# First loads in pieces on two queues, sum of squares and rotary angles on VectorE, constant matmuls ahead of the first product

### What is the reference?

```python
def rms_norm(x, g):
    y = x * lax.rsqrt(jnp.mean(x * x, axis=-1, keepdims=True) + 1e-6)
    return y * g

h = rms_norm(x, g_mix)
proj = h @ w_in                  # GLA q, k, v, r, gate code; attention q, k, v
log_a = log_sigmoid(ga_low @ w_gla_gate_up + b_gla_gate) / 16
oa = gated linear attention, 4 heads, chunks of 64
qb, kb = partial_rope(qb, positions), partial_rope(kb, positions)
         # ang = positions * inv_freq, then cos(ang) and sin(ang)
ob = dilated window attention, 8 heads, three patterns
x = x + concat(oa, ob) @ w_out
x = x + peer(rms_norm(x, g_peer))     # 8 heads x 16 experts of 16384, rows gathered
x = x + (p @ w_ple_proj) * sigmoid(rms_norm(x, g_ple) @ w_ple_gate)
return rms_norm(x, g_final)
```

### Which lines change?

The first tile of x is loaded in two halves, each with its own semaphore; the first weight chunk is loaded in three slices (k = 0, k = 1 and 2, k = 3 to 7) in place of two, the first of them issued by ScalarE's queue. The square of the first tile is made by VectorE straight into the sum; the other squares stay on ScalarE, and VectorE adds them. The range reduction of the rotary angles moves from GpSimd to VectorE, with each multiply and subtract in one instruction. TensorE makes 13 products of a 128x128 tile of ones with itself before it waits for the first operands. Some semaphores are shared between stages.

```diff
@@ -335,14 +335,17 @@
                  "pT_done pT_ready mixed mixed_read o_done o_summed o_ready cat_done catT_hi "
                  "catT_lo out_done projected x_scaled x_turned hT_hi hT_lo summed rstd").split()
         m = {n: sem(f"m_{n}") for n in names}
-        x_in = [sem(f"m_x_in{k}") for k in range(KD)]
-        first_in = [sem(f"m_first_in{i}") for i in range(2)]
+        x_in = s["x_in"]
+        first_in = [sem(f"m_first_in{i}") for i in range(3)]
+        half_in = sem("m_half_in")
 
         k_swapped = [sem(f"m_k_swapped{i}") for i in range(2)]
 
-        FIRST_PARTS = (slice(0, 2), slice(2, KD))
+        FIRST_PARTS = (slice(0, 1), slice(1, 3), slice(3, KD))
 
         half_seq = SEQ // 2
+        WARM = 13
+        FIRST_AFTER = (0, 2, 3)
         X_PIECES = [(0, slice(0, half_seq)), (0, slice(half_seq, SEQ)), *((k, slice(0, SEQ)) for k in range(1, KD))]
 
 
@@ -378,14 +381,23 @@
                     W.left["T", t] = (m["unit_done"], plain[u])
         W.used.update({C_OUT + c: (m["out_done"], c + 1) for c in range(D // CW)})
 
+        def load_first(queue, i):
+
+            ks = FIRST_PARTS[i]
+            queue.dma_start(W.raw(C_GK)[:, ks, :], W.src(C_GK).rearrange("p (k c) -> p k c", k=KD)[:, ks, :])\
+                .then_inc(first_in[i], 16)
+
+        def wait_x(eng, i):
+
+            eng.wait_ge(half_in if i == 0 else x_in[X_PIECES[i][0]], 16)
+
         def sync(sp):
-            sp.dma_start(gT[:], a["g_mixT"]).then_inc(m["g_in"], 16)
-            for k in range(KD):
-                sp.dma_start(big_raw[:, KD + k, :], a["xT"][:, k, :]).then_inc(x_in[k], 16)
-                if k < 2:
-                    ks = FIRST_PARTS[k]
-                    sp.dma_start(W.raw(C_GK)[:, ks, :], W.src(C_GK).rearrange("p (k c) -> p k c", k=KD)[:, ks, :])\
-                        .then_inc(first_in[k], 16)
+            for i, (k, tokens) in enumerate(X_PIECES):
+                sp.dma_start(big_raw[:, KD + k, tokens], a["xT"][:, k, tokens]).then_inc(half_in if i == 0 else x_in[k], 16)
+                if i == 0:
+                    sp.dma_start(gT[:], a["g_mixT"]).then_inc(m["g_in"], 16)
+                if k in (1, 2):
+                    load_first(nc.sync, k)
             sp.dma_start(ident[:], a["ident"]).then_inc(m["const_in"], 16)
             W.load(sp, 1)
             sp.dma_start(pos_i[:, 0:KEYTOK], a["positions"].partition_broadcast(P)).then_inc(m["pos_in"], 16)
@@ -437,7 +449,7 @@
                 W.load(sp, n)
 
             sp.wait_ge(*W.left["T", OWN])
-            sp.dma_start(keys, a["keysT"]).then_inc(s["keys_in"], 16)
+            sp.dma_start(keys, a["keysT"]).then_inc(x_in[3], 16)
             for n in range(C_WQ + 4, C_GATE + 2):
                 W.load(sp, n)
 
@@ -446,25 +458,6 @@
             G.memset(ones[:], 1.0).then_inc(m["ones"], 1)
             G.memset(a_place[:], 1.0).then_inc(m["ones"], 1)
             steps = Steps(pool, m["pool"])
-            for k in range(KD):
-                pool.wait_ge(m["x_sq"], k + 2)
-                if k == 0:
-                    G.tensor_copy(sq_sum, sq[0]).then_inc(m["sq_used"], 1)
-                else:
-                    pool.wait_ge(m["sq_used"], k)
-                    G.tensor_tensor(sq_sum, sq_sum, sq[k % 2], ALU.add).then_inc(m["sq_used"], 1)
-
-            pool.wait_ge(m["pos_in"], 64)
-            steps(G.tensor_copy(angle[:, 0:KEYTOK + 1], pos_i[:, 0:KEYTOK + 1]))
-            G.tensor_scalar(turns[:, KEYTOK:ANGLES], freq_row[:], angle[:, KEYTOK:KEYTOK + 1], None, ALU.mult)
-            steps(G.tensor_scalar(angle[:, 0:KEYTOK], angle[:, 0:KEYTOK], freq[:, 0:1], None, ALU.mult))
-            steps(G.tensor_copy(angle[:, KEYTOK:ANGLES], turns[:, KEYTOK:ANGLES]))
-            steps(G.tensor_scalar(turns, angle, 0.15915494309189535, 12582912.0, ALU.mult, ALU.add))
-            steps(G.tensor_scalar(turns, turns, 12582912.0, None, ALU.subtract))
-            for part in (6.28125, 1.93500518798828125e-3, 3.0199159819567529e-7):
-                steps(G.tensor_scalar(sin_all[:], turns, part, None, ALU.mult))
-                steps(G.tensor_tensor(angle, angle, sin_all[:], ALU.subtract))
-            G.tensor_scalar(angle, angle, 3.1415925, -3.1415925, ALU.min, ALU.max).then_inc(m["rotary_ready"], 1)
 
             pool.wait_ge(m["sin_ready"], 2)
             steps(G.tensor_tensor(cos_all[:], cos_all[:], cos_all[:], ALU.mult))
@@ -495,18 +488,20 @@
                 A(W.part(C_GK, 0)[:, ks, :], W.raw(C_GK)[:, ks, :], ACT.Copy).then_inc(m["first_hi"], 1)
 
 
+            load_first(nc.scalar, 0)
             act.wait_ge(m["ones"], 1)
             A(o_t[:, 0:1], ones[:, 0:1], ACT.Copy)
             act.wait_ge(m["g_in"], 16)
             for i, (k, tokens) in enumerate(X_PIECES):
-                act.wait_ge(x_in[k], 16)
+                wait_x(act, i)
                 raw = big_raw[:, KD + k, tokens]
                 A(big[:, k, tokens], raw, ACT.Copy, scale=gT[:, k:k + 1]).then_inc(m["x_hi"], 1)
-                if k >= 2:
-                    act.wait_ge(m["sq_used"], k - 1)
-                A(sq[k % 2][:, tokens], raw, ACT.Square).then_inc(m["x_sq"], 1)
-                if i in (0, 2):
-                    first_hi(i // 2)
+                if k >= 3:
+                    act.wait_ge(m["sq_used"], k - 2)
+                if k:
+                    A(sq[k % 2], raw, ACT.Square).then_inc(m["x_sq"], 1)
+                if i in FIRST_AFTER:
+                    first_hi(FIRST_AFTER.index(i))
             W.hi(act, 1)
             W.hi(act, 2)
             for t in range(NT):
@@ -677,15 +672,35 @@
 
             dve.wait_ge(m["g_in"], 16)
             for i, (k, tokens) in enumerate(X_PIECES):
+                if k == 0:
+                    wait_x(dve, i)
+                    raw = big_raw[:, KD, tokens]
+                    steps(TT(sq_sum[:, tokens], raw, raw, ALU.mult))
+                else:
+                    dve.wait_ge(m["x_sq"], k)
                 dve.wait_ge(m["x_hi"], i + 1)
-                dve.wait_ge(m["x_sq"], i + 1)
                 V.scalar_tensor_tensor(out=big[:, KD + k, tokens], in0=big_raw[:, KD + k, tokens],
                                        scalar=gT[:, k:k + 1], in1=big[:, k, tokens].bitcast(F32),
                                        op0=ALU.mult, op1=ALU.subtract).then_inc(m["x_lo"], 1)
-                if i in (0, 2):
-                    first_lo(i // 2)
+                if i in FIRST_AFTER:
+                    first_lo(FIRST_AFTER.index(i))
+                if k:
+                    if k > 1:
+                        dve.wait_ge(m["sq_used"], k - 1)
+                    TT(sq_sum, sq_sum, sq[k % 2], ALU.add).then_inc(m["sq_used"], 1)
             W.lo(dve, 1)
             W.lo(dve, 2)
+
+            dve.wait_ge(m["pos_in"], 64)
+            steps(V.tensor_copy(angle[:, 0:KEYTOK + 1], pos_i[:, 0:KEYTOK + 1]))
+            TS(turns[:, KEYTOK:ANGLES], freq_row[:], angle[:, KEYTOK:KEYTOK + 1], None, ALU.mult)
+            steps(TS(angle[:, 0:KEYTOK], angle[:, 0:KEYTOK], freq[:, 0:1], None, ALU.mult))
+            steps(V.tensor_copy(angle[:, KEYTOK:ANGLES], turns[:, KEYTOK:ANGLES]))
+            steps(TS(turns, angle, 0.15915494309189535, 12582912.0, ALU.mult, ALU.add))
+            steps(TS(turns, turns, 12582912.0, None, ALU.subtract))
+            for part in (6.28125, 1.93500518798828125e-3, 3.0199159819567529e-7):
+                steps(V.scalar_tensor_tensor(out=angle, in0=turns, scalar=-part, in1=angle, op0=ALU.mult, op1=ALU.add))
+            TS(angle, angle, 3.1415925, -3.1415925, ALU.min, ALU.max).then_inc(m["rotary_ready"], 1)
 
             dve.wait_ge(m["stat_sum"], 1)
             steps(TS(stat_v, ps[:, 7, 0:NT], 1.0 / D, EPS, ALU.mult, ALU.add))
@@ -928,9 +943,13 @@
                 return last
 
 
+
+            pe.wait_ge(m["ones"], 1)
+            for i in range(WARM):
+                mm(ps[:, 7, 0:P], ones[:], ones[:], start=True, stop=True)
             for k in range(KD):
-                if k in (0, 2):
-                    pe.wait_ge(m["first_lo"], k // 2 + 1)
+                if k in (0, 1, 3):
+                    pe.wait_ge(m["first_lo"], (k + 1) // 2 + 1)
                 for t in range(NT):
                     if t == 0:
                         pe.wait_ge(m["x_lo"], k + 2 if k else 1)
@@ -967,7 +986,7 @@
             keys_product(0, 1)
 
             pe.wait_ge(m["ones"], 1)
-            pe.wait_ge(m["sq_used"], KD)
+            pe.wait_ge(m["sq_used"], KD - 1)
             pe.wait_ge(m["gk_copied"], NT)
             for t in range(NT):
                 last = mm(ps[:, 7, t:t + 1], sq_sum[:, t * P:(t + 1) * P], ones[:, 0:1], start=True, stop=True)
@@ -1274,11 +1293,15 @@
 
         HALF = TOPK // 2
 
-        names = ("q_copied q_turned g_in final_in iota x_scaled turned hT_hi hT_lo summed rstd dve q_done qr_ready s_done "
+        names = ("q_copied q_turned iota x_scaled turned hT_hi hT_lo summed rstd dve q_done qr_ready s_done "
```

(18 more changed lines are left out.)

### What did one profiled run look like?

The page is one execution under the profiler, slowest core; times in us unless marked ns, Lnnn a source line. Parts: engine busy times, 40 slices in busy tenths (PEclk is TensorE's granted clock), DMA queues, the critical chain, the costliest instruction groups (busy, mean ns, idle before and its releaser), DMA issues.

```text
span 700.4 us, 7079 instructions; the slowest of 8 cores (684.5 to 700.4 us)
## 1 busy us (share of the span) xinstructions
PE 541.4 (77%) x2420; PEld 356.7 (51%) x2420; DVE 411.3 (59%) x872; ACT 295.7 (42%) x633; POOL 247.2 (35%) x176
## 2 busy tenths in 40 slices
PE   3898989999999856776775875975866857867565
PEld 3897889988889743332331432422422422422145
DVE  3957468543533466755746747647638647653357
ACT  5730645243225443344353533534434443543343
POOL 2997032032005823423333333432533335334211
PEclk9999999699999985899999998998999989989988
DMA  8842253141069876999999999999999999999980
GB/s 226 292 129 59 73 163 98 61 121 61 1 205 321 271 234 224 322 327 345 333 337 337 324 344 342 333 334 318 341 335 332 342 326 330 331 346 327 342 286 30
DMA packets 33206, 178.62 MB, mean 255 GB/s; under 512 B 3713, under 2 KB 10258, under 8 KB 13074
## 3 DMA queue, kind: packets, MB, share of 16 engines
q0 software_dynamic: 18432, 134.23, 57.0%
q1 hardware_dynamic: 14738, 43.94, 20.2%
HBM read 177.24 MB, written 0.52 MB: 254 GB/s over the span
## 4 chain that ended last, share of the span: by engine, by line
PE 39%; DMA 36%; DVE 14%; ACT 6%; issue 3%; POOL 0%; SPq 0%; DVEq 0%; ACTq 0%
DMA x_rows<-in_experts,x_expert 32%; PE ps L1593 10%; PE ps L916 8%; DVE x_rows L1488 4%; PE ps L925 4%; PE ps L1110 2%; PE ps L1643 2%; DMA big_raw<-in_xT 2%; PE ps L1098 2%; PE ps L1206 1%; DMA m_late_raw<-in_w_chunks 1%; PE ps L1064 1%; PE ps L1076 1%; ACT x_diag L1359 1%; DVE big L191 1%
## 5 line engine op out<-in xcount | busy, mean ns | idle before, releaser
L1593 PE MATMUL ps<-x_rows,x_diag 128*128 128x512 f32 x508 | 267.2, 655 | 109.8 <-ACT x_diag L1359 109.4
L1488 DVE CUSTOM_DVE_ANT_0 x_rows<-x_rows,xg 128x1024 f32<-128x1024 f32 x128 | 156.1, 1225 | 147.1 <-DMA x_rows<-in_experts,x_expert 146.5
L1317 POOL DMA_INDIRECT x_rows<-in_experts,x_expert x128 | 143.6, 1122 | 255.0 <-PE ps L1593 245.3
L1593 PEld LDWEIGHTS ps<-x_rows,x_diag 128*128 128x128 f32 x508 | 94.7, 205 | 237.3 <-ACT x_diag L1359 162.1
L1350 ACT ACTIVATE x_acts<-x_dots,s_norm 128x1 f32<-128x1 f32 x128 | 37.6, 294 | 221.7 <-DVE x_dots L1488 220.8
L916 PE MATMUL ps<-w_H,big 128*128 128x256 f32 x320 | 65.6, 300 | 0.0
L1565 PE MATMUL ps<-big,hT 128*128 128x256 f32 x168 | 55.1, 430 | 7.2 <-POOL big L191 7.0
L916 PEld LDWEIGHTS ps<-w_H,big 128*128 128x128 f32 x320 | 54.7, 206 | 0.7 <-issue 0.6
L1359 ACT ACTIVATE x_diag<-s_ident,x_weight 128x128 f32<-128x128 f32 x127 | 51.0, 401 | 4.2
L916 PE MATMUL ps<-w_L,big 128*128 128x256 f32 x160 | 47.4, 296 | 0.0
L1565 PEld LDWEIGHTS ps<-big,hT 128*128 128x128 f32 x168 | 30.5, 218 | 26.8 <-issue 19.7
(11 more groups left out here) (291 smaller groups left out, 845.1 us busy)
## 6 DMA issues: line engine op xcount, KB each, us to landing
w_L_raw<-in_w_chunks SPq DMA_DIRECT2D x13, 1024.0 KB, 7.7
big_raw<-in_w_chunks SPq DMA_DIRECT2D x8, 1024.0 KB, 10.8
big_raw<-in_xT SPq DMA_DIRECT2D x8, 512.0 KB, 12.5
big_raw<-in_x_before SPq DMA_DIRECT2D x6, 512.0 KB, 4.2
w_H_raw<-in_w_chunks SPq DMA_DIRECT2D x3, 1024.0 KB, 9.4
m_late_raw<-in_w_chunks SPq DMA_DIRECT2D x2, 1024.0 KB, 10.1
x_rows<-in_experts,x_expert POOLq DMA_INDIRECT x128, 13.6
m_k_raw<-in_w_chunks SPq DMA_DIRECT2D x1, 1024.0 KB, 10.5
```

Of the source, the lines that this page charges most:

```text
L1317: nc.gpsimd.indirect_dma_start(rows[i % RING][:], None, a["experts"], bass.IndirectOffsetOnAxis(ap=expert[:, i:i + 1], axis=0))\
L1488: V.tensor_tensor_reduce(out=u, in0=u, in1=xg[:], scale=1.0, scalar=0.0, op0=ALU.mult, op1=ALU.add, accum_out=dots[:, i:i + 1]).then_inc(m ...
L1593: last = mm(ps[:, 4 + half, :], diag[i % DIAG][:], rows[i % RING][:, D + half * BANK:D + (half + 1) * BANK], start=(i == 0), stop=(i == LA ...
```

### How long did it take before?

| what | value |
|---|---|
| time, median of 3 runs | 726.24 us (703.69, 726.24, 726.27) |
| span of the profiled execution, slowest core | 700.4 us (cores: 684.5 to 700.4) |
| PE busy / DVE busy | 541.4 us (77%) / 411.3 us (59%) |
| ACT busy / POOL busy | 295.7 us (42%) / 247.2 us (35%) |
| DMA over the span | 178.62 MB, 255 GB/s |
| chain that ended last | PE 39%, DMA 36%, DVE 14%, ACT 6%, issue 3% |

### What did the forecast say?

Up to 42 us TensorE's first product was taken to set the path, then a serial chain. Minus 3, 2, 1 and 3.5 sum to minus 9.5, from 703.69 us to 694 us expected, range 686 to 718.

### What happened to the run time?

The edit saved 1.2% of the run time.

The changed kernel took 693.43 us (median of 4, 692.6 to 695.58). Its ratio to the kernel before is 0.9875 with a 95% interval of [0.9856, 0.9893], about 8.8 us of 702 to 704. A second set on another chip gave 0.9869 [0.9825, 0.9913].

What follows compares the result with a forecast made beforehand.

Steps and rivals of the forecast that it cites:

- Minus 3 for an earlier first product: Start of TensorE's first product: first operands ready near 8.5 us instead of 11.46 by the changed loads, minus 3 us.
- Minus 2 for a warm TensorE: First k of the first product: constant products fill the wait, so its matmuls run at the short time, minus 2 us.
- Minus 1 for shorter waits inside the product: First product: without GpSimd beside it VectorE needs some 2.7 us per k, below TensorE's 3.3; waits shrink, minus 1 us.
- The angles fit beside the next product: After the first product: the rotary angles, some 7 us of VectorE, fit beside TensorE's next product of about 8 us.
- Minus 3.5 for the statistics: Statistics chain: without GpSimd beside it, a 1.82 us 128x8 operation and the few like it fall to some 0.2, minus 3.5 us.
- Nothing later changes: After the statistics: the chain down to the gathers of the expert rows is serial, so the gain arrives at the end.
- The sum of minus 9.5: Whole kernel: the gains for first operands, first k, waits inside the phase and statistics, together minus 9.5 us.
- The strongest way to the other side: VectorE's passes stay long beside the loads; added squares and angles land on the path, cost some 14 us, time 708 us.
- The start of the sum: Whole kernel: the time before the change from which the forecast counted, 703.69 us, nearest to the profiled span.

### Why the total was met and its parts were not

The main cause of the gain of 8.8 us (ratio 0.9875) is that GpSimd no longer adds the squares while VectorE makes the low parts of x. With the sum alone put back on GpSimd the ratio rose from 0.9869 to 0.9932 on one chip, 4.4 us, and the statistics started at 52.75 us in place of 47.39. With the sum and the rotary angles both put back, and only the new loads and constant products left, the kernel took 697.8 and 699.9 us beside 697.1 to 700.3 for the kernel before; with these two moves alone, the old loads and no constant products, the ratio was 0.9907. So the sum alone carries about half of the gain in time, and 5.4 of the 7.6 us by which the keys' products end earlier. Beside GpSimd's add a VectorE pass over a 128x1024 tile takes 3.35 to 3.4 us, without it 1.28. The first is more than the 3.0 us that TensorE needs for a tile's 24 matmuls, so VectorE set the pace: in the kernel before a later tile took 3.34 us on TensorE, on six of the 8 cores. With the passes over the weights between them VectorE fell further behind: it was busy for 25.00 of the 25 us from 17.4 to 42.4 us, while TensorE had one hole of 1.8 us and smaller ones. With both jobs on VectorE and the loads as before, TensorE did the 192 matmuls of the first product in 26.96 us without a hole, in place of 30.9 (two different cores). The Trainium skill, on the page "SBUF — State Buffer", section "Who interferes with whom", says that a VectorE instruction with two inputs in SBUF and a GpSimd instruction that reads SBUF exclude each other on a shared port. The traces agree: the low part has two such inputs, and both engines' instructions then show the same length of about 3.3 us.

**Minus 3 for an earlier first product.** The start came 4.0 us earlier (10.88 to 6.87 us in the mean), more than forecast, but hardly any of it arrived at the end of the product. With the old loads and no constant products the product started at 10.44 us, and the statistics still began at 47.41 us, as early as with the new loads and the constant products (47.74 and 47.39). The new loads without the constant products gave 46.52, so they were worth 0.9 us and not 3. This is the first step that failed: the forecast added the head start to the end without asking when the second tile of x would come. With the warm start TensorE needs 3.1 us for the first tile; the second reached ScalarE at 9.7 to 11.1 us in the changed kernel, against 10.9 to 11.9 before on the four cores where it was waited for, with the DMA engines already 97 to 100% busy. Halving one load and issuing a slice from another queue changes the order of bytes, not their number.

**Minus 2 for a warm TensorE.** The first 24 matmuls did take 3.1 us in place of the 4.8 to 5.8 of the kernel before. (The forecast's own figures, 0.234 and 0.136 us for a matmul, give 2.4 us for 24 and not the 2.2 it names.) But they were followed by a wait for the second tile, and the kernel without the constant products put its statistics at 46.5 us, 0.9 earlier than with them. The time thought saved lay ahead of a wait that ends on a DMA. This step failed too. What is more, over the 4 us behind the wait the 8 cores had a mean granted clock of 0.50 to 0.66, with full speed at 2.4 GHz. The page "TensorE: Matmul & The Clock Gate" of the Trainium skill, section "What's actually happening", has 1.2 GHz as the level of an idle engine; the trace agrees, with 0.50 granted on core 1 after 5.2 us of idleness.

**Minus 1 for shorter waits inside the product.** The mechanism, two engines slowing each other, was read rightly from the lone half-size pass of 0.75 us. It was sized far too small. Both jobs moved, with the loads as before, bring the start of the statistics from 52.41 to 47.41 us: 5.0 us and not 1. The forecast took TensorE's busy time in one window, 22.94 us for 169 matmuls, for TensorE's own and got 3.3 us per tile, so only the 2 us of idle time in it seemed to be up for gain. But the pace in that window was VectorE's, 3.34 us per tile; without GpSimd beside it TensorE did seven tiles in 21.3 us, 3.0 each. Two of the 8 cores of the kernel before show who set it: behind the hole of 1.9 us their clock fell to 0.50 and a tile took 4.6 us, where the others had 3.2, yet TensorE caught up at 3.0 us per tile and the product was no longer than on the other cores, 30.9 us.

**The angles fit beside the next product.** Right: they took 6.3 us on VectorE (7 forecast), which then still waited 3.8 us.

**Minus 3.5 for the statistics.** The chain itself shrank from 7.5 us (52.43 to 59.97) to 3.7 (48.23 to 51.98), as forecast. But TensorE meanwhile does a product of 5.56 us, which now ends last, so the path gains 2.1 us. The term was mis-sized: a wait can only shrink to the length of the work beside it. With the angles alone back on GpSimd the chain was 2.8 us longer in the mean, and the keys' products ended 0.8 to 1.2 us later.

**Nothing later changes.** Nearly so. In the means the product behind the statistics starts 6.75 us earlier (60.02 to 53.27) and the keys' products end 7.64 us earlier. 0.6 of these 0.9 us is in TensorE's restart: before, it had waited 2.1 us for the chain, and that product took 1.56 to 2.89 us, 1.9 in the mean, where now it takes 1.29 without a wait. The two cores with 2.9 us had a granted clock of about 0.5 in it. The last 1.2 us up to the 8.8 of the time are not tied to a cause; single cores differ by 15 us in span.

The sum of minus 9.5 met a gain of 8.8 by luck: the 5 us given to loads and warm start were not there, the statistics gave 1.4 us less than their 3.5, the term for the moved work was 4 us too small, and some 2 us came further on. The total of 694 us was therefore no proof of its parts.

**The strongest way to the other side**, passes that stay long beside the loads (708 us), did not come about: the pass took 1.28 us while the DMA engines were 76% busy.

**The start of the sum.** The forecast counted from 703.69 us, the time nearest to the profiled span, and not from the median of 726.24 us. The measured ratio, too, rests on 702.33 and 703.69 us for the kernel before. The upper end of the range, 718 us, was kept because of the 726 us; the changed kernel's four times lie from 692.6 to 695.58.

What stays open: at the marks at 47 and 82 us the new loads and the constant products together bring nothing, by the times (ratio 0.9907 without them, 0.9869 and 0.9875 with them) they might bring up to 2.7 us later on. The intervals overlap, and no mechanism for it was seen. That the loads alone gain 0.9 us and the constant products cost 0.9 rests on one profiled execution of each kernel, in which single cores differ by 1 to 4 us.

### What carries over to other kernels?

Before an engine's spare time is filled with work, look whether its instructions and those of a neighbour on the path get longer side by side; moving work to a busier engine pays when the pair excludes each other (here 1.28 + 1.22 us on one engine against 3.35 on each of two). An engine that shows as busy is not thereby at its own pace: take its cost per step from a stretch in which nothing feeds it late (here 3.0 us per tile, not 3.3). An earlier start is worth only what the next input allows: follow the second and the third load as well before counting it. And a warm-up ahead of a stage whose second step waits for a DMA can leave the engine with a slower clock just where it no longer waits.

### What did the runs show of the hardware?

- Small VectorE operations suffer as well as large ones: in the statistics beside GpSimd's 776-element instructions, single 128x8 operations took 0.67 to 1.87 us (the longest, in the kernel with the angles alone put back, has a single input), others between them 0.17. Without GpSimd all took 0.17.
- The same range reduction of 776 angles takes 26 to 27 us on GpSimd (from 37.97 us on, kernel before, core 2) and 6.3 us on VectorE, where it has 10 instructions in place of 13.
- Constant products from 1 to 6 us, 3.1 us of real ones and then 3 to 5 us of idleness left TensorE at a mean granted clock of 0.50 to 0.66 in the next 4 us, 0.50 on three of the 8 cores. Without the constant products, 5.8 us of slow matmuls and 1.4 us of idleness, core 5 was granted 1.00 there. From 12 to 22 us all 8 cores were below 1.00 with the constant products (0.66 to 0.83), and three of 8 without them (0.83).
- The granted clock of the windows is no sign of a fast start: in the kernel before the window from 11.4 to 17.4 us shows 1.00 while a matmul took 0.23 us, and from 16.7 to 38 us with the old loads it shows 1.00 as well, at 0.126 us for one. At the start of a kernel the spacing of the matmuls shows the speed, and the clock row does not.
